# First norm, first expert choice and last pair of gathers regrouped in a two-layer expert-retrieval trunk

### Which function is being tuned?

```python
def layer_norm(x, g, b):
    mu = jnp.mean(x, axis=-1, keepdims=True)
    xc = x - mu
    var = jnp.mean(xc * xc, axis=-1, keepdims=True)
    return xc * lax.rsqrt(var + LN_EPS) * g + b

def peer_ffn(h, w_q, sub_keys, u_tab, v_tab):        # in blocks of 128 tokens
    q = (xt @ w_q).reshape(128, 8, 2, 128)
    s = jnp.einsum('thcd,hckd->thck', q, sub_keys)
    s1, i1 = lax.top_k(s[:, :, 0], 16)
    s2, i2 = lax.top_k(s[:, :, 1], 16)
    cand = (s1[..., :, None] + s2[..., None, :]).reshape(128, 8, 256)
    cidx = (i1[..., :, None] * 128 + i2[..., None, :]).reshape(128, 8, 256)
    best, pos = lax.top_k(cand, 16)
    eidx = jnp.take_along_axis(cidx, pos, axis=-1)
    g = jax.nn.softmax(best, axis=-1)
    act = gelu(jnp.einsum('thkd,td->thk', u_tab[eidx], xt))
    return jnp.einsum('thk,thkd->td', g * act, v_tab[eidx])

def reference(x, p, ...):                            # x (1, 256, 1024), 2 layers
    h = layer_norm(x, ln_in_g, ln_in_b)
    for i in range(2):
        mix = token_mixers(h, w_in[i], w_out[i], ...)   # two kinds of attention
        h = layer_norm(ALPHA * h + mix, ln1_g[i], ln1_b[i])
        r = ALPHA * h + peer_ffn(h, w_q[i], sub_keys[i], u[i], v[i])
        gate = sigmoid(r @ ple_wg[i] + ple_bg[i])
        r = r + gate * (p[i] @ ple_wp[i])
        h = layer_norm(r, ln2_g[i], ln2_b[i])
    return h
```

### Which lines change?

- First norm of tile 0: the tokens are only centred and scaled, transposed, and get gain and shift as per-partition scalars while they are copied out of PSUM, half by ScalarE and half by VectorE. The tokens with gain and shift in rows are made behind that (embed0b), and the broadcast load of these parameters stands behind the first weight blocks and the constants in the queue.
- The vectors for lambda and the sub-norm gain of run 0 are loaded by two broadcast DMAs from ScalarE's queue; before, TensorE spread them (par).
- The early products (wake) work on a tile that VectorE fills with ones, and not on the loaded identity; there are 15, not 8.
- The choice of the first head is made in two halves of eight experts (choose_first, choose_rest), and the first eight gathers wait for the first half alone. A lookup there takes both indices in one set of instructions.
- The last pair of columns of the last phase: Gelu, scaling and products are done for each column by itself. The bias product of the last block (zbias) stands ahead of that pair, and the last warm products (warm1) one pair later.

```diff
-               (f"zblend{_c}", None, None, 62), (f"zsum{_c}", 62, None, None), ("warm1", 62, None, None)]
-LAST_CLOSE = [(f"ztake{_d}", None, 0, None), (f"zbias{_d}", 0, None, None), (f"zrT{_d}", 0, 0, None), (f"znorm{_c}", None, 0, 0),
+               (f"zblend{_c}", None, None, 62), (f"zsum{_c}", 62, None, None), (f"zbias{_d}", 63, None, None), ("warm1", 63, None, None)]
+LAST_CLOSE = [(f"ztake{_d}", None, 0, None), (f"zrT{_d}", 0, 0, None), (f"znorm{_c}", None, 0, 0),
               (f"zgate{_d}", 0, 0, None), (f"zblend{_d}", None, None, 0), (f"zsum{_d}", 0, None, None), (f"znorm{_d}", None, 0, 0)]
-START_PE = ("wake T par idx dq0 dq1 dk0 dk1 iw ds0 ix sq0 sq1 dv0 dv1 dpt sk0 dpv sk1 ss0 sv0 sv1 mT0 mix0a spt0 spt1 mix1p spv mix1a mT1 "
+START_PE = ("wake T idx dq0 dq1 dk0 dk1 iw ds0 ix sq0 sq1 dv0 dv1 dpt sk0 dpv sk1 ss0 sv0 sv1 mT0 mix0a spt0 spt1 mix1p spv mix1a mT1 "
             "T1+ mix0b mix1b idxa+ h1T pq0a ps0 idxb+ dq0+ pq1a init ps1 dq1+ dk0+ dk1+").split()
 START_ACT = ("embed0 T par idx dq1 dk1 iw ix exps0 exps1 sq1 dv1 dpt dpv sk1 rms sexp0 sexp1 sv1 mT0 embed1 spt0 spt1 mT1 T1+ n1a "
              "h1T pq0a ps0 idx+ pq1a C0a ps1 dq1+").split()
-START_DVE = ("embed0 ds0 ix sel0 sel1 wts0 wts1 sel2 sel3 far rms rms2 ss0 embed1 merge n1a n1b A0a B0a C0a C0b").split()
+START_DVE = ("start embed0 T embed0b ds0 ix sel0 sel1 wts0 wts1 sel2 sel3 far rms rms2 ss0 embed1 merge n1a n1b first rest").split()
...
             sp.dma_start(res[:], x_d[0]).then_inc(x0_landed, 16)
-            sp.dma_start(rows[:, 0, :], prm_d[4 * P_IN:4 * P_IN + 8, :].rearrange("a d -> (a d)")[None, :].broadcast_to([128, 2 * D])
-                         ).then_inc(lnin_landed, 16)
-
...
                 if part == "idx" and run is MIX[0]:
-                    sp.dma_start(fixed[:, 128:FCOLS], fixed_d[:, 128:FCOLS]).then_inc(fixed_landed, 16)
+                    sp.dma_start(fixed[:, F_IDA:FCOLS], fixed_d[:, F_IDA:FCOLS]).then_inc(fixed_landed, 16)
+                    sp.dma_start(rows[:, 0, :], prm_d[4 * P_IN:4 * P_IN + 8, :].rearrange("a d -> (a d)")[None, :].broadcast_to([128, 2 * D])
+                                 ).then_inc(lnin_landed, 16)
...
                     for j, col in enumerate(columns_of(phase, p)):
+                        if phase == 0 and col == 0:
+                            pool.wait_ge(first_picked, 1)
                         for g, (h0, nh) in enumerate(GROUPS):
-                            if col == PK * h0:
+                            if col == (FIRST if phase == 0 and g == 0 else PK * h0):
                                 pool.wait_ge(rows_picked, len(GROUPS) * phase + g + 1)
...
-                if part == "T":
+                if part == "T" and n == 0:
+                    act.wait_ge(*full_at(run, "hT0"))
+                    bk, taken = bank_of(run, "hT0")
+                    for c in range(4):
+                        ins = A(xT[:, c, :], bk[:, T * c:T * c + T], ACT.Identity, scale=gain_in[:, c:c + 1], bias=gain_in[:, KC + c:KC + c + 1])
+                    ins.then_inc(taken, 1)
+                elif part == "T":
                     for i in range(2):
                         take(run, f"hT{i}", quarter(xT, i))
-                if part == "par":
+                if part == "par" and n == 0:
+                    act.wait_ge(z_ready, 2)
+                    at = 4 * P_PAR
+                    act.dma_start(lam_vecs, prm_d[at:at + 1, 0:4 * DH].broadcast_to([128, 4 * DH])).then_inc(par_landed, 16)
+                    act.dma_start(dgain[:], prm_d[at + 1:at + 2, 0:DV].broadcast_to([128, DV])).then_inc(par_landed, 16)
+                elif part == "par":
                     take(run, "par", lam_vecs, slice(0, 4 * DH), last=False).then_inc(par_ready, 1)
                     take(run, "par", dgain[:], slice(4 * DH, 4 * DH + DV), last=False).then_inc(par_ready, 1)
...
+                if phase == LAST and p == PAIRS - 1:
+                    act.wait_ge(diag_ready, 2 * P + 2)
+                    for j in range(2):
+                        act.wait_ge(dot_ready, 2 * P + j + 1)
+                        A(gel[:, s + j:s + j + 1], dots[:, s + j:s + j + 1], ACT.Gelu).then_inc(gelu_done, 1)
+                        act.wait_ge(gelu_done, P + j + 1)
+                        A(dg[:, s + j, 0:w], dg[:, s + j, 0:w], ACT.Identity, scale=gel[:, s + j:s + j + 1]).then_inc(dg_ready, 1)
+                    return
...
+            def variance():
+                settle()
+                V.bn_aggr(mv[:], stats[:].rearrange("p a s -> p (a s)")).then_inc(L.sem, L.one())
+                settle()
+                V.tensor_scalar(rstd[:, 0:1], mv[:, 1:2], EPS, None, ALU.add).then_inc(L.sem, L.one())
+                settle()
+                V.reciprocal(rstd[:, 1:2], rstd[:, 0:1]).then_inc(var_ready, norms.one())
...
+                if part == "start":
+                    V.memset(ex[:, 0, 0:T], 1.0).then_inc(wake_ready, 1)
+                    V.memset(v16[:], TAKEN).then_inc(L.sem, L.one())
+                    V.memset(i16f[:], 0.0).then_inc(L.sem, L.one())
                 if part == "embed0":
                     for i in range(2):
                         stat(i, half_of(res, i), [(x0_landed, 16)])
-                    norm_a([half_of(res, 0), half_of(res, 1)], h_of(run), params(rows[:, 0, :], 0), [(lnin_landed, 16)])
-                    norm_b(h_of(run), params(rows[:, 0, :], D), h_ready)
+                    variance()
+                    dve.wait_ge(rstd_ready, norms.n)
+                    for i in range(2):
+                        V.tensor_scalar(half_of(h_of(run), i), half_of(res, i), mv[:, 0:1], rstd[:, 2:3], ALU.subtract, ALU.mult
+                                        ).then_inc(z_ready, 1)
+                if part == "T":
+                    dve.wait_ge(*full_at(run, "hT1"))
+                    dve.wait_ge(ident_landed, 16)
+                    bk, taken = bank_of(run, "hT1")
+                    for c in range(4):
+                        ins = V.tensor_scalar(xT[:, 4 + c, :], bk[:, T * c:T * c + T], gain_in[:, 4 + c:5 + c], gain_in[:, KC + 4 + c:KC + 5 + c],
+                                              ALU.mult, ALU.add)
+                    ins.then_inc(taken, 1)
+                if part == "embed0b":
+                    dve.wait_ge(lnin_landed, 16)
+                    gains, shifts = params(rows[:, 0, :], 0), params(rows[:, 0, :], D)
+                    for i in range(2):
+                        V.tensor_tensor(half_of(h_of(run), i), half_of(h_of(run), i), gains[i], ALU.mult).then_inc(L.sem, L.one())
+                    settle()
+                    for i in range(2):
+                        V.tensor_tensor(half_of(h_of(run), i), half_of(h_of(run), i), shifts[i], ALU.add).then_inc(h_ready, 1)
...
+            def eight(at, done):
+                half = slice(at, at + FIRST)
+                V.tensor_scalar(posb[:, 0, 0:FIRST], pos[:, 0, half], 240, None, ALU.bitwise_and).then_inc(L.sem, L.one())
+                V.tensor_scalar(posb[:, 1, 0:FIRST], pos[:, 0, half], 15, None, ALU.bitwise_and).then_inc(L.sem, L.one())
+                settle()
+                V.tensor_copy(posf[:, :, 0:FIRST], posb[:, :, 0:FIRST]).then_inc(L.sem, L.one())
+                settle()
+                hot = sc[:, 6, :].rearrange("p (c s j) -> p c s j", c=2, j=PK)
+                V.tensor_tensor(hot, posf[:, :, 0:FIRST, None].broadcast_to([128, 2, FIRST, PK]),
+                                steps[:, :, None, :].broadcast_to([128, 2, FIRST, PK]), ALU.is_equal).then_inc(L.sem, L.one())
+                settle()
+                V.tensor_tensor(hot, hot, i16f[:, 0:2, None, :].broadcast_to([128, 2, FIRST, PK]), ALU.mult).then_inc(L.sem, L.one())
+                settle()
+                V.tensor_reduce(sel[:, :, 0:FIRST], hot, axis=AX.X, op=ALU.add).then_inc(L.sem, L.one())
+                settle()
+                V.scalar_tensor_tensor(rows_of[:, 0, half], sel[:, 0, 0:FIRST], float(NKEYS), sel[:, 1, 0:FIRST], ALU.mult, ALU.add
+                                       ).then_inc(done, 1)
+            def choose_first(run):
+                dve.wait_ge(*taken_at(run, "ps0"))
+                for c in range(2):
+                    V.max(v16[:, c, 0:8], keys[:, c, :]).then_inc(L.sem, L.one())
+                settle()
+                for c in range(2):
+                    V.max_index(i16[:, c, 0:8], v16[:, c, 0:8], keys[:, c, :]).then_inc(L.sem, L.one())
+                V.tensor_tensor(cand[:, 0, 0:8], v16[:, 0, 0:8, None].broadcast_to([128, 8, PK]),
+                                v16[:, 1, None, :].broadcast_to([128, 8, PK]), ALU.add).then_inc(L.sem, L.one())
+                settle()
+                V.tensor_copy(i16f[:, 0:2, 0:8], i16[:, 0:2, 0:8]).then_inc(L.sem, L.one())
+                V.max(best[:, 0, 0:8], sc[:, 0, 0:8 * PK]).then_inc(L.sem, L.one())
+                settle()
+                V.max_index(pos[:, 0, 0:8], best[:, 0, 0:8], sc[:, 0, 0:8 * PK]).then_inc(L.sem, L.one())
```

(82 more changed lines are left out.)

### What does the profiler show before the change?

One profiled execution on the slowest core, in us unless ns is written; L12 is line 12 of the kernel. 1 busy time (PEld: TensorE's weight loads), 2 busy tenths in 40 slices (PEclk: granted clock), 3 DMA queues, 4 the chain that ended last, 5 costly groups with the idle time before them and its releaser, 6 DMA issues.

```text
span 1617.7 us, 22195 instructions
## 1 busy us (share of the span) xinstructions
PE 1196.3 (74%) x8248; PEld 618.2 (38%) x8248; DVE 1040.5 (64%) x2615; ACT 597.0 (37%) x1771; POOL 582.8 (36%) x516
## 2 busy tenths in 40 slices
PE   8999858696878599684786969779687667433556
PEld 8676414232533174231452328324253223111222
DVE  1547986745888843753678784584588858654554
ACT  1313334533344324441243532453342434222333
POOL 0013443343343332242334432244444534444441
PEclk8999989897989799797897979979797977555557
DMA  8689999999999999999999999999999999999994
GB/s 337 226 342 421 421 421 419 421 421 420 421 397 387 397 408 421 421 421 420 421 418 420 421 420 420 420 414 421 421 419 420 418 420 414 423 421 422 418 419 199
DMA packets 91340, 652.33 MB, mean 403 GB/s; under 512 B 10144, under 2 KB 11360, under 8 KB 12384
## 3 DMA queue, kind: packets, MB, share of 16 engines
q0 software_dynamic: 73728, 536.90, 80.1%
q1 hardware_dynamic: 17280, 113.88, 17.3%
q10 hardware_dynamic: 224, 0.13, 0.0%
HBM read 649.82 MB, written 1.05 MB: 402 GB/s over the span
## 4 chain that ended last, share of the span: by engine, by line
DMA 39%; PE 31%; DVE 18%; ACT 6%; POOL 3%; issue 3%; ACTq 0%; SPq 0%; DVEq 0%; POOLq 0%
DMA rows<-uv_dram,rows_of 38%; PE bank L1171 9%; DVE rows L1131 9%; PE acc L1481 9%; PE bank L1189 5%; POOL rows L577 3%; PE acc L1476 2%; ACT dg L768 2%; PE bank L1409 1%; ACT ex L681 1%; ACT L764 1%; PE bank L1438 1%; ACT gel L764 1%; DVE i L834 1%; DVE i L825 1%
## 5 line engine op out<-in xcount | busy, mean ns | idle before, releaser
L577 POOL DMA_INDIRECT rows<-uv_dram,rows_of x512 | 582.6, 1138 | 1005.4 <-PE acc L1481 650.7
L1131 DVE CUSTOM_DVE_ANT_0 rows<-rows,hb 128x1024 f32<-128x1024 f32 x384 | 463.5, 1223 | 330.5 <-DMA rows<-uv_dram,rows_of 326.5
L1481 PE MATMUL acc<-rows,dg 64*64 64x512 f32 x3072 | 457.2, 718 | 249.7 <-ACT dg L768 248.9
L764 ACT ACTIVATE gel<-dots 128x2 f32<-128x2 f32 x256 | 51.9, 203 | 765.5 <-DVE dots L1131 756.7
L1481 PEld LDWEIGHTS acc<-rows,dg 64*64 64x64 f32 x3072 | 112.2, 152 | 509.5 <-ACT dg L768 346.2
L1131 DVE CUSTOM_DVE_ANT_0 rows<-rows,kept 128x1024 f32<-128x1024 f32 x128 | 155.4, 1224 | 119.1 <-DMA rows<-uv_dram,rows_of 117.4
L1476 PE MATMUL acc<-rows,dg 128*32 128x256 f32 x1024 | 109.8, 571 | 150.0 <-ACT dg L768 149.8
L1189 PE MATMUL bank<-wring,xT 128*128 128x512 f32 x352 | 163.8, 612 | 0.1
L768 ACT ACTIVATE dg<-dg,gel 128x64 f32<-128x64 f32 (+1 forms) x512 | 147.0, 334 | 24.6 <-ACT gel L764 1.1
L1171 PEld LDWEIGHTS bank<-xT,wring 128*128 128x128 f32 x1248 | 144.8, 195 | 20.4 <-issue 15.4
L1171 PE MATMUL bank<-xT,wring 128*128 128x128 f32 x1248 | 149.9, 281 | 3.1 <-DVE sc L874 2.4
(11 more groups left out here) (191 smaller groups left out, 1069.0 us busy)
## 6 DMA issues: line engine op xcount, KB each, us to landing
wring<-wmix_dram SPq DMA_DIRECT2D x70, 1024.0 KB
wring<-wclose_dram SPq DMA_DIRECT2D x15, 1024.0 KB
kept<-wmix_dram SPq DMA_DIRECT2D x12, 1024.0 KB, 14.2
rows<-uv_dram,rows_of POOLq DMA_INDIRECT x512
rows<-wmix_dram SPq DMA_DIRECT2D x5, 1024.0 KB, 13.7
rows<-prm_dram SPq DMA_DIRECT2D x2, 1024.0 KB, 17.1
wring<-wmix_dram SPq DMA_DIRECT2D x2, 512.0 KB
res<-x_dram SPq DMA_DIRECT2D x1, 512.0 KB, 3.5
```

Source lines behind the costliest of these rows:

```text
L577: pool.indirect_dma_start(out=rows[:, slot, :], out_offset=None, in_=uv_d[phase // TILES], in_offset=bass.IndirectOffsetOnAxis(ap=rows_of[ ...
L764: A(gel[:, s:s + 2], dots[:, s:s + 2], ACT.Gelu).then_inc(gelu_done, 1)
L1131: V.tensor_tensor_reduce(out=rows[:, s, 0:D], in0=rows[:, s, 0:D], in1=tokens, scale=1.0, scalar=0.0, op0=ALU.mult, op1=ALU.add, accum_out ...
L1481: ins = MM(acc[HT * j:HT * j + HT, 512 * r:512 * r + 512], dg[at, s, :], rows[at, s, D + 512 * j:D + 512 * j + 512], start=False, stop=Fal ...
```

### How long did it take before?

| what | value |
|---|---|
| time, median of 3 runs | 1617.83 us (1617.52 to 1617.96) |
| the profiled execution: its time, its span | 1619.57 us, 1617.7 us |
| TensorE busy | 1196.3 us (74%) |
| VectorE busy | 1040.5 us (64%) |
| ScalarE busy | 597.0 us (37%) |
| DMA engines, mean rate over the span | 403 GB/s |
| DMA busy share, 30 to 40 us, 40 to 50 us, 110 to 120 us | 0.54, 0.41, 0.72 |
| DMA busy share, 120 us to 1590 us | 0.99 to 1.02 in every stretch looked at |

### What was expected?

TensorE's dense queue and the preceding norm's waits bound the opening, full DMA engines the stretch from about 120 us to the tail. Gains of 3 + 2.3 + 1.2 + 1.5 = 8 us gave 1609.8 us, range 1605.5 to 1614.

### What happened to the run time?

Run time stayed within half a per cent, down by 0.41%.

| | before | changed |
|---|---|---|
| time, median | 1617.67 us (6 runs, 1613.73 to 1621.35) | 1609.47 us (6 runs, 1608.81 to 1611.83) |
| profiled execution: time, span | 1619.57 us, 1617.7 us | 1610.02 us, 1608.2 us |
| start of the first transposes, of the first projection | 9.79 us, 12.45 us | 7.41 us, 9.91 us |
| first gather, eighth gather | 114.10 us, 125.49 us | 102.61 us, 119.77 us |
| last (512th) gather | 1587.56 us | 1578.89 us |

The ratio of the times is 0.9959, with a 95% interval of 0.9944 to 0.9975: faster, by 4 to 9 us.

The account below looks back on a forecast made before the run.

Parts of the forecast that it names:

- Earlier start: Opening: two plain vector passes and no lambda products let transposes start near 7.2 us, first projection near 9.4 us; 3 us gained.
- Clock: From 10 to 20 us: early products run without waiting for a load; 2.3 us back of up to 3.4 us lost.
- The weights stay ahead: First projections, 22.42 us with hardly a pause: weight loads were estimated to keep ahead of TensorE; no separate size.
- First choice in halves: First gathers: eight experts release the first 4 to 5 us sooner; the eighth still waits for TensorE; 1.2 us counted.
- Tail: End: one column's products precede the last landing, bias products leave the chain; 2 us less 0.5 us for lower clock.
- the shift passes through the full stretch: From about 120 us to the tail: bringing the first gathers forward should reach the end almost whole.
- The strongest way to the other side: Around 110 to 125 us: earlier gathers compete with TensorE's weight blocks, stalls eat the 8 us, 1618 us; slower given 0.03.

### Why the prediction's time held, and where its steps missed

The main cause of the gain is the first norm: with gain and shift moved behind the transposes, TensorE gets its transposes at 7.41 us and not at 9.79 us, directly behind the early products, and so starts the projections 2.5 us earlier and at the full clock. With the norm, its load and lambda's products put back alone, and everything else left changed, the gain was gone: ratio to the kernel before 1.0005 (0.9987 to 1.0022), where the whole change measured 0.9959 (0.9944 to 0.9975) and, the second time, 0.9976 (0.9962 to 0.9991). The whole change wasn't timed together with that run, but three other variants were, on the same chip, which keep the new norm: medians of 1612.28 to 1613.29 us beside 1614.50 us. The three parts weren't put back one by one, so the norm's share among them is argued from the order of the waits. In the run with the norm put back, the eighth gather of the first phase, the last that waits for a weight block to give its slot free, left at 123.66 us and not at 119.77 us (neither trace has the later fall of the clock that the last section tells of).

The prediction was 1609.8 us by a sum of four terms, 8 us in all. The measured median was 1609.47 us, but by the two ratios the gain is 4 to 6.6 us: that the forecast lies 0.3 us from the median is luck, and three of its steps failed. The terms, one by one:

- **Earlier start, 3 us forecast, 2.5 us found** (first projection at 9.91 us, before at 12.45 us). The reading was right: two plain vector passes took 1.00 us, and the lambda products were gone. A little was off, as 9.4 us had been expected: the copies out of PSUM ended at 9.85 us, VectorE's last.
- **Clock, 2.3 us forecast, 2.5 us found.** The first projections took 22.42 us before, at a granted clock of 0.50 from 11 us to about 18 us; the same 176 instructions took 19.92 us with the old early products and the new norm, in a run that didn't wait for weights. The forecast put this down to the early products. The runs put it down to the missing gap in front of the transposes as well (1.75 us before): with only the eight old products, but the transposes right behind them, the clock was full from 10 us on, but the projections ended 1.2 us later than in the changed kernel. With the fifteen new ones, but 3.10 us of idle time behind them, it was at the lower level again for the transposes and the first products. With the old tail put back, a change far behind this stretch, the fifteen were done earlier, and 1.18 us of idle time behind them left the clock at 1.00.
- **"The weights stay ahead": this step failed.** TensorE, earlier and faster, now waits for the third weight block at 15.5 us. From 9.91 us to 30.40 us the projections took 20.49 us, against the 19.92 us without a wait: 0.6 us. The same loads stand ahead of that block in its queue as before, in another order, and the DMA engines were full (share 1.02 from 10 to 20 us), so an engine that asks for the block sooner has to wait. The two new loads of lambda's vectors, 192 KB from ScalarE's queue, were issued at 8.06 and 8.43 us while the block was under way; whether the wait is theirs wasn't tried.
- **First choice in halves, 1.2 us forecast, nothing found at the point that counts: this step failed.** The first gather left 11.49 us earlier, some 5 us of it due to the halves. But the eighth slot is freed by TensorE's products for tile 1, and the eighth gather came 27.09 us after the first expert queries began on TensorE, where it was 26.68 us before. With the choice made in one piece, the eighth gather left 0.3 us later (121.79 us against 121.48 us, in traces with the same fall of the clock). Counted from the first expert queries it was 27.60 us against 27.06 us there, so half a microsecond may be the halves', but 33.08 us against 33.05 us at the ninth gather. The ratio of that run to the kernel before, 0.9983 (0.9968 to 0.9998), can't be told from that of the whole change. The prediction had named this wait and still counted a part of the gain.
- **Tail, 1.5 us forecast, 1.2 us found on average, by another way.** From the last dot product's start to the end it took 15.47 us and 16.04 us with the old tail, and 13.52, 14.03, 14.60, 15.37 and 15.37 us with the new one: 15.76 - 14.58 = 1.2 us. The forecast let one column's products run ahead of the last landing and took the bias products, 1.0 us, off the chain. **Neither came about: this step failed, and its size came out near by luck.** The bias products and the warm products, moved one pair later, stood before both columns' products; the first took 1.01 us and the second 2.74 to 3.71 us, and the last column's products began 1.1 us (1594.38 to 1595.47 us) and 2.1 us (1592.87 to 1594.95 us) after their operand was ready, in two traces. What came instead was the clock: the gate products behind them took 3.71 us in every trace, and 4.80 us and 5.37 us with the old tail. With the warm products alone moved back one pair, the first column's products did run ahead, by 2.40 us, but the gate products took 6.23 us.

Sum of what was found: 2.5 + 2.5 - 0.6 - 0.4 + 1.2 = 5.2 us, inside both intervals. (The 0.4 us is the 27.09 us against 26.68 us of the fourth point.) The forecast sum was larger by the 1.2 us of the first choice, the 0.6 us of the weights and half a microsecond of the start; the medians of the first measurement hid that.

The forecast that the shift passes through the full stretch wasn't contradicted: from the eighth gather to the last it was 1462.1 us before, 1459.1 us and 1457.1 us in two traces of the changed kernel, and 1457.3 to 1464.0 us in the five variants. This spread of 7 us, from one trace to another, is larger than any one term, and so the terms are told by traces and not by times. The strongest way to the other side, earlier gathers that starve TensorE around 110 to 125 us, wasn't seen as a wait for weights; the 0.4 us belong to a later copy by ScalarE (below).

### What carries over to other kernels?

Look for the gap in front of TensorE's first long run of products: closing it paid twice here, 2.5 us for the time and, together with the early products, 2.5 us for the clock behind it. When several things bring work forward to the same point, find the one wait that ends last there (here the eighth slot, not the first gather) and count only what moves that. A filler product in an in-order queue also stands before what follows it: place it where the engine has to wait anyway, and price the hold against the clock that it buys.

### What did the runs show of the hardware that was not expected?

- The clock can fall while TensorE is busy without a pause. From 34 to 38 us, behind products with few columns or half the rows (projection to 4 columns, scores on 64 rows), two traces of the same kernel had granted clocks of 1.00 and 0.62, and the 64 instructions behind them took 7.34 us in the one and 8.42 us in the other. Five of eight traces, the kernel before among them, have such a fall there, to 0.57 to 0.62. What decides it wasn't tried. The Trainium skill, page "TensorE: Matmul & The Clock Gate", Part 1, says of a kernel's start that the count of slow products varies from run to run; here the traces show such a variation 34 us into the kernel.
- ScalarE's copy of the second head's queries began 1.02 us after their products ended in the changed kernel (107.63 us, 106.61 us) and 0.04 us after them with the choice in one piece (108.16 us, 108.12 us). TensorE lost some 0.4 us by it. The cause wasn't tried.
